# Own-row retention: transposes of normed rows, Q, K and gated heads issued as DMA transposes from SyncE

### What does this kernel compute?

```python
h = rmsnorm(x, g_mix)
z = h @ w_in
rq, rk, rv, rg, aq, ak, av, gl = split(z)
rq = rotate(rq, ret_freq)
rk = rotate(rk, ret_freq) * 128 ** -0.5
# per chunk n of 128 rows and head
scores = (qc @ kc.T) * inner_decay
inner  = scores @ vc
kv     = (kc * k_decay).T @ vc
cross  = (qc * q_decay) @ state_before_chunk
y = rmsnorm(inner + cross, ret_gn)
ret_branch = (silu(rg) * y) @ w_ret_out
```

### What was edited?

The turns of `xn` for tiles 17 to 31, and of `kf`, `qf` and `rb` for tiles 16 to 31, become DMA transposes from SBUF to SBUF that SyncE (SP) issues. Per own tile that is 24 products of TensorE and three ACT copies of 128x1024 less, and four DMA transposes (256, 128, 128 and 256 KB) more. Tiles 0 to 16 keep `x_tr` and `x_cp`. The counters `r_trqk`, `r_trb` and `r_aT` go; the waits on them become waits on the completion of the DMA transposes. SP's other work in these steps is one load of rows and one of rotation tables.

```diff
+        ev += [(h, "x_tr", T), (h + 0.6, "x_cp", T)] if T <= NT else [(n + (11.6 if late else 4.5), "x_dt", T)]
...
-                   (s + 10.6 + y, "g1", T), (s + 12.3 + y, "qk_tr", T), (s + 1.8, "k_rope", T), (s + 4.1 + q, "q_rope", T),
+                   (s + 10.6 + y, "g1", T), (s + (18.9 if T == NT else 6.4), "k_dt", T), (s + 8.8 + q, "q_dt", T), (s + 1.8, "k_rope", T), (s + 4.1 + q, "q_rope", T),
...
-            dt = (0.3, 3.2, 3.3, 6.6, 6.7, 10.05, 10.7)
+            dt = (0.3, 3.2, 3.3, 6.6, 6.7, 9.2)
...
-            ev += [(late + x, w, T) for x, w in zip(dt, ("o_sq", "o_t", "o_pow", "o_rs", "rb", "rb_tr", "rb_cp"))]
+            ev += [(late + x, w, T) for x, w in zip(dt, ("o_sq", "o_t", "o_pow", "o_rs", "rb", "rb_dt"))]
...
+def x_turned(k, T):
+    return (k.n_hT, T + 1) if T <= NT else (k.x_dT[T % 2], 16 * ((T - NT + 1) // 2))
+def qk_turned(k, t):
+    return k.r_qkT[t % 2], 32 * (t // 2 + 1)
+def rb_turned(k, t):
+    return k.r_rbT[t % 2], 16 * (t // 2 + 1)
...
         if what == "k":
-            pe.wait_ge(k.n_hT, T + 1)
+            pe.wait_ge(*x_turned(k, T))
...
         if what == "s":
-            pe.wait_ge(k.r_qkT, t + 1)
+            pe.wait_ge(*qk_turned(k, t))
...
         if what == "o_sq":
             if t >= 1:
-                act.wait_ge(k.r_trb, t)
+                act.wait_ge(*rb_turned(k, t - 1))
...
+        if what == "x_dt":
+            if T == NT + 1:
+                sp.wait_ge(k.r_g, 1)
+            if T == NT + 6:
+                sp.wait_ge(k.r_g, 3)
+            sp.wait_ge(k.n_xn, T + 1)
+            sp.dma_start_transpose(out=k.hT_own[:, :, (T - NT) * 128:(T - NT + 1) * 128], in_=k.xn[T % 3][:]).then_inc(k.x_dT[T % 2], 16)
+        if what == "k_dt":
+            t = T - NT
+            sp.wait_ge(k.r_kf, T + 1)
+            if t == 0:
+                sp.wait_ge(k.r_st, 2)
+            if t >= 2:
+                sp.wait_ge(k.r_o, 2 * (t - 1))
+            sp.dma_start_transpose(out=hv(k.qkT[t % 2][:, 512:1024], 4, 128), in_=k.kf[T % 2][:]).then_inc(k.r_qkT[t % 2], 16)
+        if what == "q_dt":
+            t = T - NT
+            sp.wait_ge(k.r_qf, t + 1)
+            sp.dma_start_transpose(out=hv(k.qkT[t % 2][:, 0:512], 4, 128), in_=k.qf[t % 2][:]).then_inc(k.r_qkT[t % 2], 16)
+        if what == "rb_dt":
+            t = T - NT
+            sp.wait_ge(k.r_rb, 4 * (t + 1))
+            if t == 0:
+                sp.wait_ge(k.r_g, 3)
+            if t == 8:
+                sp.wait_ge(k.n_xn, 24)
+            if t == 12:
+                sp.wait_ge(k.n_xn, NT2)
+            o = t % 4 * 128
+            sp.dma_start_transpose(out=k.actT4[:, t // 4, :, o:o + 128], in_=k.rb[:]).then_inc(k.r_rbT[t % 2], 16)
```

More of the change, by code:

```diff
@@ L99, in seq_ret @@
         ev += [(n + (3.0 if late else 0.5), "x_sq", T), (n + (9.3 if late else 1.7), "x_rs", T),
-               (n + (10.4 if late else 3.3), "x_sc", T), (h, "x_tr", T), (h + 0.6, "x_cp", T), (row_free(T), "x_in", T),
+               (n + (10.4 if late else 3.3), "x_sc", T), (row_free(T), "x_in", T),
                (b[T - 3] + (3.3 if T < NT + 3 else 6.0) if T >= 1 else n, "r_tab", T)]
+        ev += [(h, "x_tr", T), (h + 0.6, "x_cp", T)] if T <= NT else [(n + (11.6 if late else 4.5), "x_dt", T)]
         s, e = b[T], b[T + 1]
@@ L115, in seq_ret @@
             ev += [(s, "k", T), (s + 2.0 + q, "q", T), (s + 3.75 + q, "v0", T), (s + 5.75 + q, "v1", T), (s + 8.3 + y, "g0", T),
-                   (s + 10.6 + y, "g1", T), (s + 12.3 + y, "qk_tr", T), (s + 1.8, "k_rope", T), (s + 4.1 + q, "q_rope", T),
+                   (s + 10.6 + y, "g1", T), (s + (18.9 if T == NT else 6.4), "k_dt", T), (s + 8.8 + q, "q_dt", T), (s + 1.8, "k_rope", T), (s + 4.1 + q, "q_rope", T),
                    (s + 4.6, "kf", T), (s + 7.0 + q, "qf", T), (s + 5.6 + q, "v_cp", T), (s + 10.1 + y, "silu0", T),
-                   (s + 12.3 + y, "silu1", T), (s + 12.5 + y, "gn", T), (s + 13.0 + y, "qk_cp", T)]
+                   (s + 12.3 + y, "silu1", T), (s + 12.5 + y, "gn", T)]
             if T < NT2 - 1:
@@ L125, in seq_ret @@
             late = {0: g + 0.0, 1: 0.0}[int(T >= NT2 - 2)]
-            dt = (0.3, 3.2, 3.3, 6.6, 6.7, 10.05, 10.7)
+            dt = (0.3, 3.2, 3.3, 6.6, 6.7, 9.2)
             if T == NT2 - 2:
-                dt = (0.3, 2.9, 3.0, 4.3, 4.4, 6.8, 7.4)
+                dt = (0.3, 2.9, 3.0, 4.3, 4.4, 6.6)
             if T == NT2 - 1:
-                dt = (7.4, 10.0, 10.1, 11.4, 11.5, 13.6, 14.2)
-            ev += [(late + x, w, T) for x, w in zip(dt, ("o_sq", "o_t", "o_pow", "o_rs", "rb", "rb_tr", "rb_cp"))]
+                dt = (7.4, 10.0, 10.1, 11.4, 11.5, 13.4)
+            ev += [(late + x, w, T) for x, w in zip(dt, ("o_sq", "o_t", "o_pow", "o_rs", "rb", "rb_dt"))]
         if NT <= T < NT2 - 1:
@@ L272, in pt_users @@
 def pt_users():
-    uses = [w for w in SEQ if w[0] in ("rb_tr", "qk_tr", "tr", "ob_tr") or w[0] == "x_tr" or (w[0] == "e" and w[1] % 2 == 0)]
+    uses = [w for w in SEQ if w[0] in ("x_tr", "tr", "ob_tr") or (w[0] == "e" and w[1] % 2 == 0)]
     return dict(zip(uses[1:], uses[:-1]))
@@ L560, in sems @@
         self.n_hT = s("n_hT")
+        self.x_dT = [s("x_dT%d" % i) for i in range(2)]
         self.w_rk = s("w_rk")
@@ L586, in sems @@
         self.r_gn = s("r_gn")
-        self.r_trqk = s("r_trqk")
-        self.r_qkT = s("r_qkT")
+        self.r_qkT = [s("r_qkT%d" % i) for i in range(2)]
         self.r_S = s("r_S")
@@ L597, in sems @@
         self.r_rb = s("r_rb")
-        self.r_trb = s("r_trb")
-        self.r_aT = s("r_aT")
+        self.r_rbT = [s("r_rbT%d" % i) for i in range(2)]
         self.w_k = [s("w_k%d" % i) for i in range(2)]
@@ L673 @@
 N_F = 3 * NT
+TR_D = NT + 1
+TR_F = TR_D + NT
 def pt_copied(k, use):
@@ L679, in pt_copied @@
         return k.n_hT, i + 1
[L680 to L683, removed]
     if what == "e":
-        return k.n_hT, N_D + i + 1
+        return k.n_hT, TR_D + i + 1
     return k.b_cp, ATT.copy_no[use]
+def x_turned(k, T):
[4 more added lines that the diff above has]
+    return k.r_rbT[t % 2], 16 * (t // 2 + 1)
 def step_of(q):
@@ L767, in up @@
         if fg == 0 and j == 0:
-            pe.wait_ge(k.n_hT, N_D + 4 * tg + 4)
+            pe.wait_ge(k.n_hT, TR_D + 4 * tg + 4)
         if u == 2:
@@ L856, in pe_program @@
             ins.then_inc(k.r_S, 1)
[L857 to L862, removed]
         if what == "o":
@@ L875, in pe_program @@
                 ins.then_inc(k.r_o, 1)
[L876 to L879, removed]
         if what in ("zk", "zv", "zq"):
@@ L980, in pe_program @@
             if i == 0:
+                for t in (NT - 2, NT - 1):
+                    pe.wait_ge(*rb_turned(k, t))
                 pe.wait_ge(k.w_tro, 32)
@@ L1019, in pe_program @@
             elif i >= 3:
-                pe.wait_ge(k.n_hT, N_D + i - 1)
+                pe.wait_ge(k.n_hT, TR_D + i - 1)
             transposes(k.ptb[i % 2], k.xnE[i % 2][:], 8).then_inc(k.n_tr, 1)
@@ L1108, in act_program @@
                 act.wait_ge(k.n_sd, T - 1)
-            if T >= NT + 3:
+            if T == NT + 3:
                 act.wait_ge(k.n_tr, T - 2)
+            if T > NT + 3:
+                act.wait_ge(*x_turned(k, T - 3))
             act.activation(out=xn_of(k, T)[:], in_=k.xt[x_slot(T)][:], func=AF.Square,
@@ L1164, in act_program @@
             ins.then_inc(k.r_sq, 1)
[L1165 to L1172, removed]
         if what == "sq":
@@ L1255, in act_program @@
         if what == "e":
-            act.wait_ge(k.n_tr, N_D + i + 1)
+            act.wait_ge(k.n_tr, TR_D + i + 1)
             act.copy(out=k.actT4[:, i // 4, :, i % 4 * 128:(i % 4 + 1) * 128], in_=k.ptb[i % 2].rearrange("p (c t) -> p c t", c=8)).then_inc(k.n_hT, 1)
@@ L1394, in dve_program @@
             if scaled(i) == 1:
-                dve.wait_ge(k.r_trqk, NT)
+                for t in (NT - 2, NT - 1):
+                    dve.wait_ge(*qk_turned(k, t))
                 dve.wait_ge(k.r_kv, 2 * (NT - 1))
@@ L1461, in dve_program @@
             if i >= 2:
-                dve.wait_ge(k.n_tr, n - 1)
+                dve.wait_ge(k.n_tr, TR_D + i - 1)
             scale_row(k.xnE[i % 2][:], k.x_t[i], n, k.gmlp_b).then_inc(k.n_xn, 1)
@@ L1483, in dve_program @@
             if t >= 4:
-                dve.wait_ge(k.n_tr, n - 3)
+                dve.wait_ge(k.n_tr, TR_F + t - 3)
             scale_row(k.xnF[t % 4][:], k.x_t[t], n, k.gple_b).then_inc(k.n_xn, 1)
         if what == "f1":
-            dve.wait_ge(k.n_tr, N_F + t + 1)
+            dve.wait_ge(k.n_tr, TR_F + t + 1)
             if t >= 4:
@@ L1573, in pool_program @@
             if t >= 2:
-                pool.wait_ge(k.r_trqk, t - 1)
+                pool.wait_ge(*qk_turned(k, t - 2))
             if T >= 2:
@@ L1626, in pool_program @@
         if what == "ones":
-            pool.wait_ge(k.r_trqk, NT)
+            for t in (NT - 2, NT - 1):
+                pool.wait_ge(*qk_turned(k, t))
             pool.wait_ge(k.r_gn, NT)
```

(10 more changed lines are left out.)

### Where does the old version spend its time?

The page is one execution under the profiler, slowest core; times in us unless marked ns, Lnnn a source line. Parts: engine busy times, 40 slices in busy tenths (PEclk is TensorE's granted clock), DMA queues, the critical chain, the costliest instruction groups (busy, mean ns, idle before and its releaser), DMA issues.

```text
span 1595.8 us, 29037 instructions; the slowest of 8 cores (1577.2 to 1595.8 us)
## 1 busy us (share of the span) xinstructions
PE 1492.0 (93%) x8448; PEld 770.8 (48%) x8448; DVE 708.6 (44%) x1204; ACT 675.3 (42%) x2160; POOL 773.7 (48%) x801
## 2 busy tenths in 40 slices
PE   4889999979999999999899999999999999999997
PEld 2445555546666555555444444444444444444443
DVE  2635666536565777777522332320310301303554
ACT  3835555556767666677522222333012022032222
POOL 3736666656666777866431211236035054064443
PEclk8999999989999999999999999999999999999999
DMA  6980111291111723557662102076331233001221
GB/s 166 219 182 24 38 51 51 51 152 52 45 52 45 159 74 100 112 109 156 118 109 92 41 0 67 27 145 106 53 54 19 35 54 53 1 14 24 68 69 79
DMA packets 94054, 122.26 MB, mean 77 GB/s; under 512 B 14032, under 2 KB 73296, under 8 KB 93904
## 3 DMA queue, kind: packets, MB, share of 16 engines
q0 software_dynamic: 45808, 48.93, 20.1%
q1 hardware_dynamic: 48096, 71.50, 14.7%
HBM read 150.19 MB, written 19.14 MB: 106 GB/s over the span
## 4 chain that ended last, share of the span: by engine, by line
PE 80%; DMA 5%; DVE 5%; issue 4%; ACT 3%; POOL 1%; DVEq 0%; SPq 0%; ACTq 0%; POOLq 0%
PE pz L726 47%; PE ps L726 22%; PE pt L731 4%; DMA sb_rtb<-rtabs 2%; PE po L726 2%; DMA sb_wb<-w_in 2%; DVE sb_tB L1375 1%; DVE sb_qkf L1401 1%; ACT sb_tB L1183 1%; PE ps L926 1%; DMA sb_oTg<-scr_o 1%; PE po L946 1%; POOL sb_kf L1577 1%; PE po L794 0%; ACT sb_oTt L1208 0%
## 5 line engine op out<-in xcount | busy, mean ns | idle before, releaser
L726 PE MATMUL pz<-sb_wb,sb_hT_own 128*128 128x512 bf16 x1664 | 392.9, 381 | 0.1
L1549 POOL TENSOR_TENSOR sb_aT<-sb_rl 128x512 bf16<-128x512 f32 x128 | 133.8, 1048 | 243.9 <-ACT sb_rl L1097 243.9
L726 PEld LDWEIGHTS pz<-sb_wb,sb_hT_own 128*128 128x128 bf16 x1664 | 176.5, 112 | 137.6 <-issue 2.8
L726 PE MATMUL ps<-sb_wdn,sb_aT 128*128 128x512 bf16 x1024 | 223.9, 379 | 0.0
L726 PE MATMUL pz<-sb_actT,sb_wu 128*128 128x512 bf16 x1024 | 222.0, 379 | 0.0
L1097 ACT ACTIVATE sb_rl<-pz 128x512 f32<-128x512 f32 x128 | 76.4, 597 | 308.5 <-PE pz L726 303.1
L1660 POOL TENSOR_TENSOR sb_tA<-sb_tA,sb_tB 128x512 f32<-128x512 f32 x85 | 127.4, 1499 | 99.7 <-DVE sb_tB L1375 97.0
L1470 DVE TENSOR_TENSOR sb_x_t<-ps,sb_x_t 128x512 f32<-128x512 f32 x64 | 44.1, 691 | 274.5 <-PE ps L726 274.4
L726 PEld LDWEIGHTS pz<-sb_actT,sb_wu 128*128 128x128 bf16 x1024 | 100.1, 98 | 120.1
L726 PEld LDWEIGHTS ps<-sb_wdn,sb_aT 128*128 128x128 bf16 x1024 | 99.6, 98 | 117.5
L726 PE MATMUL pz<-sb_wb,sb_hT_pre 128*128 128x512 bf16 x464 | 117.9, 400 | 30.3 <-DVE sb_rtB L1297 14.5
(11 more groups left out here) (209 smaller groups left out, 2349.5 us busy)
## 6 DMA issues: line engine op xcount, KB each, us to landing
sb_wb<-w_in POOLq DMA_DIRECT2D x15, 1024.0 KB, 20.9
sb_tab<-atabs SPq DMA_DIRECT2D x69, 128.0 KB, 2.7
scr_att<-sb_ut SPq DMA_DIRECT2D x32, 264.0 KB, 2.1
sb_xt<-x_pre SPq DMA_DIRECT2D x16, 512.0 KB, 8.7
sb_xt<-x_own SPq DMA_DIRECT2D x16, 512.0 KB, 3.9
sb_wu<-w_up POOLq DMA_DIRECT2D x8, 1024.0 KB, 11.2
sb_wdn<-w_down POOLq DMA_DIRECT2D x8, 1024.0 KB, 15.1
y<-sb_ot SPq DMA_DIRECT2D x16, 512.0 KB, 2.6
```

What stands on the lines that cost most here:

```text
L726: ins = pe.matmul(out, l, r, start=(i == 0), stop=(i == n - 1))
L1549: pool.tensor_tensor(out=k.aT[:, j, tg * 512:(tg + 1) * 512], in0=k.rl1[u % 2][:], in1=k.rl1[u % 2][:], op=ALU.mult).then_inc(k.e_aT, 1)
```

### How fast was the old version?

| what | value |
|---|---|
| time, median of 3 runs | 1595.6 us |
| profiled execution, span of the slowest core | 1595.8 us |
| spans of the 8 cores | 1577.2 to 1595.8 us |
| PE busy, whole span | 1492.0 us (93%) |
| ACT / DVE / POOL busy, whole span | 675.3 / 708.6 / 773.7 us |
| DMA queue q1 (hardware), share of 16 engines, whole span | 14.7% |
| stretch 240 to 300 us (own rows): PE busy | 60.00 us of 60.00 |
| the same: DVE / ACT / POOL busy | 37.19 / 34.29 / 37.38 us |
| the same: DMA share, granted clock | 0.11, 1.00 |
| 300 to 360 us (end of retention, first attention weights): PE busy, DMA share | 49.41 us of 60.00, 0.85 |

### What was expected?

The prediction took TensorE to bound the own-row steps. From 1595.6 us it took 21 us for transposes removed and added 4 us for the end of the stretch: 1578.6, rounded to 1579 us, range 1573 to 1650 us.

### Did it help?

About level: a run takes 0.35% more time than it did.

The kernel after takes 1602.3 us (median of 5 runs, 1601.2 to 1602.7) against 1595.6 us before: ratio 1.0035, 95% interval 1.0024 to 1.0046. It is slower by about 6 us. The forecast was 1579 us, so both the sign and the size were missed. Some executions of either kernel are several per cent longer, at a lower granted clock on one die; all times and ratios here leave them out.

A forecast was written before the change was run, and what follows sets the result against it.

The forecast's parts named there:

- TensorE bounds the steps, and a group of 8 transposes costs 0.45 us of them: Own-row stretch: TensorE, busy 60.00 of 60.00 us, sets the pace; each group takes 0.45 us of a 13.23 us step.
- 47 groups x 0.45 = 21 us gained, all on the path: Own-row steps: 15 groups for normed rows, 16 Q with K, 16 gated heads leave TensorE, saving 21 us.
- A 256 KB transpose lands in 3 to 4 us, which mostly fits the free time of the heads' buffer: Buffer rb: 2.9 us left free in an 11.9 us step, plus perhaps 1.3 us from ACT.
- The named way to the slow side: Loop through rb: 7.5 us transposes make steps 16.5 us, 3.3 us more in each of 15, about 1645 us; slower 0.40.
- At the end of the stretch ... I take 4 us off: End of own-row stretch: last transposes wait among attention weights keeping DMA engines 85% busy; 4 us of the gain lost.

### Why was the prediction wrong?

**What the outcome comes from.** The change made the kernel about 6 us slower. It takes 13.5 us out of the steady steps and puts 17.9 us into the end of the own-row stretch, and the main cause of that loss is a wait for the one buffer `rb` of the gated heads. Two DMA transposes of the gated heads (256 KB each, tiles 13 and 14) run there beside the attention's weights, 6 MB in six loads, and take 18.2 and 11.8 us instead of 3.1 (core 5). ACT may not write its next squares into `rb` before the transpose has read it, and ACT's copies for the attention stand behind those squares: ACT was idle 17.0 and 16.4 us until they landed, and TensorE waited behind it. Of the 17.9 us, 15.4 are more idle time of TensorE and 2.6 more busy time, at a mean granted clock of 0.82 against 0.90. With only these late transposes put back on TensorE (three tiles) the kernel took 1591.0 us, 0.53% less than before; with only these three as DMA transposes and everything else as before it took 1617.4 us, 1.08% more. With all kept, but the last two tiles' heads in other buffers, so that ACT did not wait, it took 0.33% less than before, although the transposes stayed as slow: the end was 2.2 us longer than before instead of 17.9, but the attention behind it 7.6 us longer, for a cause that no run isolated.

**TensorE bounds the steps, and a group of 8 transposes costs 0.45 us of them: right.** The undisturbed steps of the kernel after last 11.89 us, where 11.9 was forecast from 13.23.

**47 groups x 0.45 = 21 us gained, all on the path: mis-sized.** Between the first and last state update, 14 steps, it should have been 14 x 1.34 = 18.8 us; it was 13.5. Steps of 11.9 are mixed with longer ones, up to 13.4 us on core 5 and 15.9 on others. In the longest one of core 5, the transpose of the heads was issued 2.3 us after they were written (213.73, 216.04): SP issued the one of Q first, began this one 0.4 us after that, and its issue took 1.95 us. ACT, DVE and at last TensorE waited:

```profile
214.43 1.18 SPq L1844 DMA_TRANSPOSE sb_qkT<-sb_qf  x1
216.04 1.95 SPq L1855 DMA_TRANSPOSE sb_actT<-sb_rb  x1
```

```profile
220.54 0.38 ACT L1164 ACTIVATE sb_rb<-po 128x256 bf16<-128x256 f32 x1 [3.94 <-DMA sb_actT<-sb_rb]
```

```profile
223.43 0.38 PE L757 MATMUL ps<-sb_v,sb_kd 128*128 128x256 bf16 x2 [1.31 <-DVE sb_R L1300]
```

**A 256 KB transpose lands in 3 to 4 us, which mostly fits the free time of the heads' buffer: right for the steady steps.** The heads landed 3.1 us after issue, Q and K in 2.5, the normed rows in 4.6. The named way to the slow side, 7.5 us in each of 15 steps, did not come about; its mechanism, the loop through the one buffer, did, but above all at the end. That 1602.3 us lies inside the stated range of 1573 to 1650 us is luck: the range reached that far for a loss in every step.

**"At the end of the stretch ... I take 4 us off": this is the step that failed.** The prediction saw the DMA engines 85% busy there and the last transposes among the weights, and priced it by a round figure instead of working the loop through with loaded landings. An estimate: before the change the buffer lay free for 4.45 us of a step, and against transposes of 11.8 and 18.2 us that is a stall of 7 and 14 us. The measured loss was 17.9 us in that stretch, 4.5 times the term. The 3 MB of weights that the attention needs much later are nearly half of it: loaded after the last transpose, they brought the second transpose back to 3.1 us and the stretch from 60.0 to 52.3 us, while the same move in the kernel before changed it by 0.5 us (42.1 to 41.6).

**What stays open.** With no DMA transpose of heads at the end, that stretch is still 45.8 us against 42.1 before, and turning the last Q and K on TensorE as well does not shorten it (46.0). Nearly all of the 3.7 us is idle time of TensorE (12.0 us against 8.4). TensorE waited 10.8 us for the attention's weights on the slowest core of the former, 7.4 on that of the kernel before. That the gain of the last step is lost because those weights set the end is the likely reading; no run isolated it. Open too are the 7.6 us of the attention when only ACT's wait is taken away, and how much of the loss the lower clock adds by itself.

### What carries over to other kernels?

Price a transfer that replaces work of an engine at the busiest place where it is used, not at its median: the landing time under load, less the free time of the buffer, is the stall. When a whole class of copies moves to the DMA engines, look for the few instances beside bulk loads and leave those where they were; here 3 of 63 decided the sign. And a wait on an in-order engine costs all that stands behind it, so a scratch write that must wait for a transfer should have another buffer, or the loads that are not urgent should go behind the transfer; here the first brought the kernel from 0.35% above the one before to 0.33% below it, and the second made it level (ratio 0.9993, 0.9979 to 1.0008).

### What did the runs show of the hardware?

A transposing transfer from SBUF to SBUF cost the DMA engines about twice what a plain load did, per byte. From 180 to 285 us the hardware queue moved 4.72 MB in 14.2% of 105 us before (core 0), that is 14.9 us or 317 GB/s, and 11.41 MB in 56.9%, 59.7 us, after (core 5). The 6.69 MB more took 44.8 us, 149 GB/s, if the plain loads cost what they did before.

```profile
q1 hardware_dynamic: 2160, 4.72, 14.2%
```

Over the whole span the packets under 512 B rose from 14032 to 64176 for 12.3 MB more, so about 245 B each, if all that came was of this size. The Trainium skill, "Advanced Engine Details and Errata", section "X-Bar Transpose (TRN2)", has transposes as fast as regular DMAs, with 350 to 400 GB/s expected; here 149 GB/s were measured, less than half of the 317 GB/s of plain loads and of the page's figure, and the measurement decides.

The issue of a transpose held SP for 1.2 us against 0.33 us of a plain load, and 7.8 us (302.51) when it stood behind the transposes of K and Q while the weights were being loaded:

```profile
299.03 2.02 SPq L1840 DMA_TRANSPOSE sb_qkT<-sb_kf  x1
301.15 1.25 SPq L1844 DMA_TRANSPOSE sb_qkT<-sb_qf  x1
302.51 7.83 SPq L1855 DMA_TRANSPOSE sb_actT<-sb_rb  x1
```

Among the same loads, but with no transposes of K and Q ahead of it, the issue took 1.6 us, and the landing still 14.5.

POOL's loads and SP's transposes go by different queues, and the loads still delayed the transposes: 11.8 to 18.2 us with loads in flight against 3.1 without. The Trainium skill, "DMA: Bandwidth & Descriptors", section "Issuing engines are not separate DMA queues", says that all of them end up on the same 16 engines and interleave; the traces agree, as the transpose of 11.8 us took 3.1 once the last 3 MB of loads had been moved behind it.
